# A mixture-of-experts decoder step: V gathers laid out as sixteen rows for eight tokens, summed in strips of TensorE, and one part of w_query loaded earlier

### What does this kernel compute?

```python
q = (ht @ w_query).reshape(T, PEER_HEADS, 2, DQ_HALF)
s1 = jnp.einsum('thd,nd->thn', q[:, :, 0], sub_keys[0])
s2 = jnp.einsum('thd,nd->thn', q[:, :, 1], sub_keys[1])
v1, i1 = lax.top_k(s1, 16); v2, i2 = lax.top_k(s2, 16)
cand = v1[..., :, None] + v2[..., None, :]            # 256 per token and head
top, pos = lax.top_k(cand, 16)
idx = jnp.take_along_axis(i1 * 128 + i2, pos, axis=-1) # flattened
g = jax.nn.softmax(top, axis=-1)
u = jnp.take(expert_u, idx, axis=0)                   # rows of 2048 floats
a = jnp.einsum('thkd,td->thk', u, h)
w = g * jax.nn.gelu(a, approximate=False)
vg = jnp.take(expert_v, idx, axis=0)
out = jnp.einsum('thk,thkd->td', w, vg)
y = rmsnorm(x + out, norm_f_g)
```

### What was edited?

A V gather now holds the sixteen experts of one head for eight tokens (partition = token in eight, expert), so its indices and weights are turned on TensorE first (`widen`, `turn_z`, `turned_idx`, `turned_w`). A weight matrix of 32 columns, of which eight columns are in use, sums it into a bank whose four strips of 32 partitions are the four quarters of the features; all V gathers go this way, and the token's own row starts the sum. The final norm works on such banks, one for 32 tokens. The fourth part of w_query goes to the place of two ring slots, which join the ring after 36 gathers.

```diff
-        ring_at = ([at_act + 3 * size([P, D])] + [at_w + s * size([P, D]) for s in (2, 3, 0, 1)]
-                   + [at_tok + s * size([P, D]) for s in range(3)])
+        ring_at = ([at_act + 3 * size([P, D])] + [at_w + s * size([P, D]) for s in (2, 3)]
+                   + [at_tok + s * size([P, D]) for s in range(3)] + [at_w + s * size([P, D]) for s in (0, 1)])
...
-        slot_of = [n % RING for n in range(len(order_of))]
+        FEW = 6
+        slot_of = [n % FEW if n < 6 * FEW else (n - 6 * FEW) % RING for n in range(len(order_of))]
...
-            for h in range(3, PH):
-                sp.wait_ge(mm_done, B_QRY + 2 * (h - 3) + 2)
+            sp.wait_ge(mm_done, B_QRY)
+            load_query(3)
+            for h, older in ((4, 0), (5, 1), (6, 2), (7, 4)):
+                sp.wait_ge(mm_done, B_QRY + 2 * older + 2)
                 load_query(h)
...
-            sp.dma_start(gf_row[:], norm_f_g.partition_broadcast(P)).then_inc(row_in, 16)
+            for c in range(4):
+                sp.dma_start(gf_c[c * STRIP:(c + 1) * STRIP, :], norm_f_g[c * 512:(c + 1) * 512].partition_broadcast(STRIP)).then_inc(row_in, 16)
...
-                        fetch(ev, V_, b - 1, s, idx_all[:, (b - 1) * TOPK + s:(b - 1) * TOPK + s + 1])
+                        fetch(ev, V_, b - 1, s, idx_turned[:, (b - 1) % 3, s:s + 1])
...
-            def weigh(b, s):
-
-                k, t = ring_slot(V_, b, s), b // PH
-                dve.wait_ge(ring_in[k], landed(V_, b, s))
...
-                v.scalar_tensor_tensor(out=y_tok[:, t, mine], in0=ring[k][:, mine], scalar=w_all[:, b * TOPK + s:b * TOPK + s + 1],
-                                       in1=y_tok[:, t, mine], op0=ALU.mult, op1=ALU.add).then_inc(dve_used, 1)
+            def widen(kind, b, src):
+
+                n = nth_z(kind, b)
+                v.tensor_tensor(widened[n % 2][:], src.unsqueeze(1).broadcast_to([P, TS, TOPK]),
+                                mod8[:].unsqueeze(2).broadcast_to([P, TS, TOPK]), ALU.mult).then_inc(widened_ready, 1)
...
+            def turned_w(b):
...
+                v.tensor_tensor(weigher[b % 2][:].rearrange("p (a b) c -> p a b c", a=4),
+                                bank[z_bank("w", b)][:, 0:TOPK].rearrange("p (a b) -> p a b", a=4).unsqueeze(3).broadcast_to(shape),
+                                own32[:].unsqueeze(1).broadcast_to(shape), ALU.mult).then_inc(z_read, 1)
...
+            def begin_sum(t, j):
+
+                rows = TS if t == 2 else P
+                for c in range(4):
+                    mm(bank[sum_bank(t, j)][c * STRIP:(c + 1) * STRIP, :], ident[0:rows, j * STRIP:(j + 1) * STRIP],
+                       x2_tok[0:rows, t, c * 512:(c + 1) * 512], start=True, stop=False)
+
+            def weigh(b, s):
+
+                k, t, j = ring_slot(V_, b, s), b // PH, s // 4
+                if s == 0:
+                    pe.wait_ge(z_read, nth_z("w", b) + 1)
+                if b % PH == 0 and s % 4 == 0:
+                    begin_sum(t, j)
                 pe.wait_ge(ring_in[k], landed(V_, b, s))
-                for j in range(4):
-                    stop = final and (b != LAST[0] or j < CUT // 512)
-                    ins = mm(bank[sum_bank(t) + j][:], diag[nth % N_DIAG][:], ring[k][:, j * 512:(j + 1) * 512],
-                             start=first, stop=stop)
-                ins.then_inc(pe_used, 1)
...
+                for c in range(4):
+                    ins = mm(bank[sum_bank(t, j)][c * STRIP:(c + 1) * STRIP, :], weigher[b % 2][:, s, :],
+                             ring[k][:, c * 512:(c + 1) * 512], start=False, stop=(b % PH == PH - 1 and s % 4 == 3))
                 ins.then_inc(pe_used, 1)
...
+            for j in range(4):
+                y_means(2 + j, [(1, j)])
+                y_scale(2 + j, [(1, j)])
```

More of the change, by code:

```diff
@@ L230, in hybrid_step @@
         soft_r = sb("soft_r", [P, 1])
-        part_ss = sb("part_ss", [P, 4])
-        last_ss = sb("last_ss", [P, 1])
+        y_sq = sb("y_sq", [P, N_SUM])
+        y_ms = sb("y_ms", [P, N_SUM])
+        y_rt = sb("y_rt", [P, N_SUM])
+        y_rs = sb("y_rs", [P, N_SUM])
+        idx_f = sb("idx_f", [P, TOPK])
+        mod8 = sb("mod8", [P, TS])
+        div8 = sb("div8", [P, TOPK])
+        idx_turned = sb("idx_turned", [P, 3, TOPK], U32)
         rstd_hj = sb("rstd_hj", [P, 2])
@@ L258, in hybrid_step @@
         two = 2 * size([P, D])
-        wq_at = (at_qk + size([P, D]), at_raw + two, at_raw)
-        wq = [sb_at(f"wq{h}", [P, KT, 2 * P], F32, wq_at[h % 3]) for h in range(PH)]
+        wq_at = (at_qk + size([P, D]), at_raw + two, at_raw, at_w, at_qk + size([P, D]), at_raw + two, at_raw,
+                 at_qk + size([P, D]))
+        wq = [sb_at(f"wq{h}", [P, KT, 2 * P], F32, wq_at[h]) for h in range(PH)]
         xs_rep = sb_at("xs_rep", [P, D], F32, at_h2T)
-        gf_row = sb_at("gf_row", [P, D], F32, at_h2T + size([P, D]))
-        y_tok = x2_tok
+        gf_c = sb_at("gf_c", [P, 512], F32, at_raw)
+        y_junk = sb_at("y_junk", [P, 512], F32, at_raw + size([P, 512]))
+        mod32 = sb_at("mod32", [P, STRIP], F32, at_raw + 3 * size([P, 512]))
+        same32 = sb_at("same32", [P, 4, STRIP], F32, at_raw + 2 * size([P, 512]))
+        y_out_at = x2_tok
         S_U, S_V = 10, 12
@@ L268, in hybrid_step, with sum_bank, total_bank @@
         QUERIES = {1: (3, 4), 2: (5, 6), 3: (7,)}
[L270 to L280, removed]
+        TILE_0, SAMPLES = [(0, j) for j in range(4)], [(2, 0)]
+        Y_ORDER = TILE_0 + SAMPLES + [(1, j) for j in range(4)]
+        def sum_bank(t, j):
+            return (4 + j, j, 4)[t]
+        def total_bank(t):
+            return 3 if t == 0 else 5
         U_, V_, US_, VS_ = "u", "v", "us", "vs"
         turn_of, done_at = {}, {}
-        n_by = {"dot": 0, "dve": 0, "pe": 0}
+        n_by = {"dot": 0, "pe": 0}
         order_of = []
@@ L318, in eaten, with nth_z, z_bank @@
             return done_at[turn_of[kind, g, s]][1]
+        z_order = [("idx", 0), ("idx", 1)]
+        for g in range(1, N_BLK + 1):
+            z_order.append(("w", g - 1))
+            if g + 1 < N_BLK:
+                z_order.append(("idx", g + 1))
+        def nth_z(kind, b):
+            return z_order.index((kind, b))
+        def z_bank(kind, b):
+            return 3 if nth_z(kind, b) <= nth_z("w", PH) else 7
         x_turned = nc.dram_tensor("x_turned", [P, KT, TP], F32, kind="Internal").ap()
@@ L547, in _ @@
             load_query(2)
-            for h in range(3, PH):
-                sp.wait_ge(mm_done, B_QRY + 2 * (h - 3) + 2)
+            sp.wait_ge(mm_done, B_QRY)
+            load_query(3)
+            for h, older in ((4, 0), (5, 1), (6, 2), (7, 4)):
+                sp.wait_ge(mm_done, B_QRY + 2 * older + 2)
                 load_query(h)
             sp.wait_ge(mm_done, B_END)
-            sp.dma_start(gf_row[:], norm_f_g.partition_broadcast(P)).then_inc(row_in, 16)
-            for nth, t in enumerate(ORDER):
-                if t == 1:
-                    break
-                sp.wait_ge(y_ready, nth + 1)
[L558 to L566, removed]
+            for c in range(4):
+                sp.dma_start(gf_c[c * STRIP:(c + 1) * STRIP, :], norm_f_g[c * 512:(c + 1) * 512].partition_broadcast(STRIP)).then_inc(row_in, 16)
+            sp.wait_ge(conv_copy, 16)
+            yp = y_prompt.rearrange("b l d -> (b l) d")
+            ys = y_sample.rearrange("b s d -> (b s) d")
+            for nth, (t, j) in enumerate(Y_ORDER):
+                sp.wait_ge(y_ready, nth + 1)
+                rows = TS if t == 2 else STRIP
+                for c in range(4):
+                    row0 = 0 if t == 2 else t * P + j * STRIP
+                    out = (ys if t == 2 else yp)[row0:row0 + rows, c * 512:(c + 1) * 512]
+                    sp.dma_start(out, y_out_at[c * STRIP:c * STRIP + rows, t, j * 512:(j + 1) * 512]).then_inc(y_out, 16)
+            sp.wait_ge(y_out, 16 * 4 * N_SUM)
         @block.gpsimd
@@ L719, in _ @@
                         pool.wait_ge(retrieved, 2)
+                    if b == 1 and s == 0 or b > 1 and s == 0:
+                        pool.wait_ge(z_read, nth_z("idx", b - 1) + 1)
                     if b < N_BLK:
@@ L966, in query_out, with scores_out @@
                 a.activation(stage[n0 % 2][:, mine], src[:, mine], ACT.Copy).then_inc(acc_read, 1)
[L968 to L974, removed]
+            def scores_out(half):
+                act.wait_ge(sc_mm, half + 1)
+                a.activation(sc[:, 1, 0, half, :], bank[MISC + (B_QRY + half) % 2][:, P:TP], ACT.Copy).then_inc(sc_ready, 1)
             def query_head(h):
@@ L1006, in _ @@
             act.sem_inc(ss_done, 1)
-            rows_out(1, 0)
+            for j in range(4):
+                rows_out(1, j)
             act.wait_ge(ms_done, 2)
             a.activation(root[:, 0:1], mean_sq[:, 0:1], ACT.Sqrt).then_inc(rt_done, 1)
-            query_out(B_QRY)
             act.wait_ge(rs_done, 2)
             soft_exp(0, P, rstd[:, 0:1])
```

(169 more changed lines are left out.)

146 lines of the change are left out of this document (75 added, 71 removed).

### What does the profiler show before the change?

One profiled execution on the slowest core, in us unless ns is written; L12 is line 12 of the kernel. 1 busy time (PEld: TensorE's weight loads), 2 busy tenths in 40 slices (PEclk: granted clock), 3 DMA queues, 4 the chain that ended last, 5 costly groups with the idle time before them and its releaser, 6 DMA issues.

```text
span 2310.3 us, 24016 instructions
## 1 busy us (share of the span) xinstructions
PE 1790.9 (78%) x9239; PEld 1275.8 (55%) x9239; DVE 1603.8 (69%) x2046; ACT 597.4 (26%) x897; POOL 937.3 (41%) x736
## 2 busy tenths in 40 slices
PE   8999999999999999958776665656545456756565
PEld 8999999999999999835443222222212122122222
DVE  5544556646555554497787888789788887688766
ACT  5333555545545544410110000001000010010001
POOL 2000110110111101257575656657676665566653
PEclk9999999999999999979897777777777777877778
DMA  9876877887878776699999999999999999999997
GB/s 249 212 191 200 231 228 244 246 246 211 255 211 253 218 226 203 236 418 423 423 427 427 427 427 427 427 427 402 427 428 427 427 427 427 428 418 426 427 427 328
DMA packets 433958, 781.58 MB, mean 338 GB/s; under 512 B 39104, under 2 KB 353368, under 8 KB 365736
## 3 DMA queue, kind: packets, MB, share of 16 engines
q0 software_dynamic: 89424, 597.80, 62.0%
q1 hardware_dynamic: 342800, 179.97, 27.7%
q10 hardware_dynamic: 1624, 2.31, 0.3%
HBM read 756.74 MB, written 23.35 MB: 338 GB/s over the span
## 4 chain that ended last, share of the span: by engine, by line
PE 51%; DMA 30%; POOL 8%; DVE 7%; issue 3%; ACT 0%; DVEq 0%; SPq 0%; POOLq 0%; ACTq 0%
DMA ring<-in_expert_v,idx_all 26%; PE bank L1732 12%; PE bank L1733 12%; PE bank L1734 12%; PE bank L1909 10%; POOL ring L709 8%; DVE ring L1489 2%; DMA ring<-in_expert_v,idx_s 2%; DVE x_tok L1508 1%; PE bank L1888 1%; DMA ring<-in_expert_u,idx_all 1%; PE bank L1844 1%; PE bank L1931 1%; PE bank L1825 1%; DMA ring<-in_expert_u,idx_s 1%
## 5 line engine op out<-in xcount | busy, mean ns | idle before, releaser
L1909 PE MATMUL bank<-ring,diag 128*128 128x512 f32 x1008 | 679.4, 837 | 473.9 <-DMA ring<-in_expert_v,idx_all 392.2
L1909 PEld LDWEIGHTS bank<-ring,diag 128*128 128x128 f32 x1008 | 263.1, 274 | 879.2 <-issue 790.1
L1489 DVE CUSTOM_DVE_ANT_0 ring<-ring,xn_tok 128x2048 f32<-128x2048 f32 x256 | 583.7, 2290 | 213.3 <-DMA ring<-in_expert_u,idx_all 207.9
L1732 PE MATMUL bank<-act_hi,w_hi 128*128 128x264 f32 x2272 | 654.4, 288 | 3.0 <-DVE w_lo L1089 3.0
L1733 PE MATMUL bank<-act_lo,w_hi 128*128 128x264 f32 x2272 | 645.2, 284 | 0.0
L1734 PE MATMUL bank<-act_hi,w_lo 128*128 128x264 f32 x2272 | 645.1, 284 | 0.0
L1089 DVE TENSOR_TENSOR w_lo<-raw,w_hi 128x2048 fp32r<-128x2048 f32 x142 | 325.6, 2293 | 318.9 <-ACT w_hi L742 318.2
L709 POOL DMA_INDIRECT ring<-in_expert_u,idx_all x256 | 425.0, 1660 | 271.2 <-DVE w_all L1489 86.9
L709 POOL DMA_INDIRECT ring<-in_expert_v,idx_all x256 | 380.7, 1487 | 278.0 <-PE bank L1909 210.9
L1732 PEld LDWEIGHTS bank<-act_hi,w_hi 128*128 128x128 f32 x2272 | 429.2, 189 | 22.2 <-issue 18.6
L1733 PEld LDWEIGHTS bank<-act_lo,w_hi 128*128 128x128 f32 x2272 | 429.4, 189 | 1.7 <-issue 1.7
(11 more groups left out here) (314 smaller groups left out, 1142.8 us busy)
## 6 DMA issues: line engine op xcount, KB each, us to landing
raw<-in_w_in SPq DMA_DIRECT2D x129, 1024.0 KB, 6.8
s_ring<-in_state_gla POOLq DMA_DIRECT2D x64, 256.0 KB, 5.8
out<-s_ring POOLq DMA_DIRECT2D x64, 256.0 KB, 5.8
raw<-in_w_out SPq DMA_DIRECT2D x16, 1024.0 KB, 5.9
wq<-in_w_query SPq DMA_DIRECT2D x8, 2048.0 KB, 24.7
v_row<-v_samples POOLq DMA_DIRECT2D x32, 256.0 KB, 6.0
ring<-in_expert_u,idx_all POOLq DMA_INDIRECT x256, 13.7
ring<-in_expert_v,idx_all POOLq DMA_INDIRECT x256, 13.7
```

Source lines behind the costliest of these rows:

```text
L1489: v.tensor_tensor_reduce(ring[k][:], ring[k][:], xn_tok[:, b // PH, :], 1.0, 0.0, ALU.mult, ALU.add, w_all[:, b * TOPK + s:b * TOPK + s + ...
L1732: mm(out, hi_, act_hi[:, k, :], start=(k == 0), stop=False)
L1909: ins = mm(bank[sum_bank(t) + j][:], diag[nth % N_DIAG][:], ring[k][:, j * 512:(j + 1) * 512], start=first, stop=stop)
```

### What were the times without the change?

| | before |
|---|---|
| median of three runs | 2310.61 us |
| profiled execution | 2312.01 us |
| its span | 2310.3 us |
| TensorE busy | 1790.9 us (78%) |
| VectorE busy | 1603.8 us (69%) |
| ScalarE busy | 597.4 us (26%) |
| GpSimd busy | 937.3 us (41%) |
| DMA, mean over the span | 338 GB/s |
| gathers (software queue) | 597.80 MB |

### Did it help?

About level: a run takes 0.35% less time than it did.

The changed kernel takes 2302.19 us (median of six runs, 2300.78 to 2304.22) against 2310.5 us, a ratio of 0.9965 with a 95% interval of 0.9955 to 0.9974. The profiled execution took 2301.7 us, its span is 2300.0 us.

The account below looks back on a forecast made before the run. The prediction took the DMA engines to bound the kernel from first gather to last; its terms, gains less a cost, summed to 2310.6 - 9.3 = 2301.3 us, forecast as 2301 us, range 2289 to 2311.

Parts of the forecast that it names:

- the early load: Ahead of the first gather: 2 MB of w_query moved into an empty DMA stretch, 4.9 us, of which 2.5 us counted.
- the end: After the last gathers: one strip of 512 columns left, scaling 2.48 to about 0.7 us, four additions gone; 4 us gained.
- DMA bounds the gather stage: First gather to last: DMA engines full at 427 GB/s, so most of the 305.1 us of V sums leaving VectorE buy nothing.
- The four matmuls of a V gather overlap: V gathers on TensorE: four matmuls of 32 columns overlap, keeping one gather below the 2.46 us its 1 MB takes.
- the strongest way to the other side: V gathers on TensorE: four strips run one after another, kernel takes about 2400 us; slower was given 0.10.
- The 6.7 us: One V gather on TensorE before the change: eight records of 837 ns.
- the remaining terms: Change of tiles 2 us and final gain row 1.8 us gained, stores made early about 1 us against.
- The dip at the change of tiles closes: From 1590 to 1600 us, where DMA fell to 314 GB/s: the dip should mostly close, 2 us gained.
- A smaller final gain row: Final gain row load: shrinks from 1 MB to 0.26 MB, 1.8 us gained.
- early stores: Stores made early: a cost of about 1 us against the gains.

### Why was the prediction right, and where its step failed?

The forecast was 2301 us in a range of 2289 to 2311; the kernel takes 2302.19 us against 2310.5. The time is right, but one of its main terms, the early load, was sized too small and for a reason that does not hold.

**The main cause.** Most of the gain is the early load of 2.10 MB of w_query together with a key selection that VectorE makes later in block 0. The early load wins nothing without the later selection. The early load alone, put into the kernel before, took 2311.08 us against 2311.15; with the key selection moved as well it took 2305.78 us against 2311.32, a ratio of 0.9977. The changed kernel with the key selection put back took 2309.8 us, and with the early load taken back, 2305.99 or 2307.5 us. The link is a wait: with the selection at its old place VectorE stood 12.7 us for scores that were still being made (13.0 with the early load alone), and no ring slot came free meanwhile. In the kernel before, eleven gathers had been issued ahead of this wait, and they kept the DMA nearly full over it. The early load sits in two of the eight slots until 36 gathers are through, so only nine were issued; with the early load alone the DMA fell to 310 GB/s from 990 to 1000 us (406 in the kernel before), and most of the bytes moved forward were lost again. With the selection moved, dots go on, slots come free, and the DMA holds 425. That the two slots are what uncovers the wait is read from the traces; that the wait must go is shown by the runs.

**The second cause is the end.** From the take-up of the last V gather to the end of the span it is 11.7 us before and 8.2 after; in the five profiles with the new end it is 7.1 to 8.2. The forecast took 4 us for it; by the traces of the kernel before and the changed kernel it is 3.5. This rests on traces; the new end was not run by itself.

Point by point:

- *DMA bounds the gather stage, and V sums leaving VectorE buy nearly nothing.* This held. Between 1300 and 1500 us both kernels move 427 GB/s. With 274.9 us of other work put back on VectorE in blocks 1 to 15 the changed kernel took 2304.57 us, a ratio of 0.9972 beside 0.9965, intervals overlapping. In that run the DMA dips to 363 GB/s from 1670 to 1690 us, about 1.1 MB or 2.6 us less than the changed kernel moves there, so the relief may be what keeps the change of tiles free of a dip.
- *The four matmuls of a V gather overlap.* This held. Eight records of one V gather take 1.06 us where the granted clock is 1.00 (2.4 GHz) and 1.94 us where it is 0.50 (1.2 GHz); with full-width weights they took 3.70 us at clock 1.00 and 6.63 us in a stretch with 0.56. That is 3.4 to 3.5 times less. The Trainium skill, "TensorE: Matmul & The Clock Gate", section "Part 3: Packing small matmuls — row/col tiling", says that matmuls on different column groups of the array run at once, and gives 2.38 times for three such tiles; the trace agrees in kind, with four strips here. So the strongest way to the other side, 2400 us with strips one after another, did not come. The 6.7 us that the forecast took for one gather on TensorE multiplies the mean of one record by eight, though records overlap: by busy time it is 679.4 us / 126 gathers = 5.4 us, between the 3.70 and the 6.63 us above.
- *The early load is worth 2.5 of its 4.9 us, because VectorE is full just behind the first gather and the ring has only six slots there.* This is the step that failed. VectorE is full behind 1010 us (19.59 of 20 us in the kernel before), but the trouble lies ahead of that, where it stood still for 12.7 us; the six slots do matter there, as two gathers fewer cover this wait. With the keys moved VectorE is as full from 990 to 1010 us (9.62 and 9.83 us of 10), and the bytes are won all the same. The step read a busy window and not the wait in front of it, and it left the moved key selection of the change out of the sum. In the place of 2.5 us the runs show nothing for the load alone and 5.3 us (3.2 to 7.4) for the load with the keys moved; taking the load back out of the changed kernel cost 3 or 4.6 us. That the total came out near is in part luck: 5.3 us and the 3.5 us of the end already make up the measured 8.3 us, and the remaining terms, 2.8 us in the forecast, left no net trace.
- *The dip at the change of tiles closes: 2 us.* It does close (314 GB/s becomes 426 from 1590 to 1600, and 394 becomes 428 in the 10 us ahead), and (33 + 113) GB/s x 10 us = 1.46 MB, or 3.4 us at 427 GB/s. About 1.9 us of it is given back between 2100 and 2200, where 427 became 419. No run changed the dip alone.
- *A smaller final gain row (1.8 us) and early stores (against, 1 us).* Neither was tried by itself; the traces do not tell them apart from the rest.

What stays open: the later key selection without the early load was not run in the kernel before, so the share of the two cannot be split there, and whether the later selection gains anything by itself is not shown. The changed kernel with the key selection put back lost more (6.9 us) than the early load wins in the changed kernel (3 to 4.6 us). Its first 143 us carry 3.4 MB less, or 8.0 us at 427 GB/s, so the loss can lie there in full: VectorE waits 15.7 us and GpSimd issues nothing for 19.2. No run splits the surplus further.

The loads of w_query come from SyncE's queue and the gathers from GpSimd's, and they still share the same 427 GB/s: the Trainium skill, "DMA: Bandwidth & Descriptors", section "Issuing engines are not separate DMA queues", says that DMAs from either run on the same 16 engines and interleave. The trace agrees: in the kernel before, with gathers and parts of w_query under way together, the DMA moved 421 GB/s from 980 to 990 us, no more than the 427 of gathers alone.

### What carries over to other kernels?

A full DMA can hide a stalled consumer: before slots of a ring are given to something else, look for the longest wait of the engine that frees the ring, and count whether what is then queued still covers it. An engine that is 98% busy in one window need not be what limits there; a wait of the same engine just ahead of it can be, so read waits in order of time and not busy shares alone. Moving work within an engine's own order, so that what it needs is ready when it gets there, can be what makes another change pay.

### What was not expected of the hardware?

GpSimd took longer to issue one gather when VectorE had more to do. The page's rows for the changed kernel (busy us, mean ns of one):

```profile
L735 POOL DMA_INDIRECT ring<-in_expert_u,idx_all x256 | 303.4, 1185 | 417.8 <-DVE w_all L1509 259.0
...
L735 POOL DMA_INDIRECT ring<-in_expert_v,idx_turned x256 | 308.1, 1203 | 323.4 <-PE bank L1968 256.4
```

and for the changed kernel with VectorE's time put back:

```profile
L735 POOL DMA_INDIRECT ring<-in_expert_u,idx_all x256 | 410.4, 1603 | 335.5 <-DVE w_all L1512 191.8
...
L735 POOL DMA_INDIRECT ring<-in_expert_v,idx_turned x256 | 390.2, 1524 | 218.8 <-PE bank L1971 124.3
```

With 274.9 us more on VectorE one issue takes 1.60 and 1.52 us in place of 1.19 and 1.20, near the 1.66 and 1.49 us of the kernel before. It stays below the 2.46 us of one gather's bytes, and no cost of it shows: between 1300 and 1500 us both kernels move 427 GB/s. Which of VectorE's operations do this is not shown. The granted clock of TensorE also fell with its load, from 0.73 (busy 122.74 us of 200) to 0.52 (87.60) between 1300 and 1500 us; no cost of that shows either, as the DMA moves 427 GB/s in both.
